# One hybrid-encoder layer on eight cores: reordering the program of its second stage, the halo, and the issue order of loads

**Trace summary.** One profiled execution on the slowest core, in us unless ns is written; L12 is line 12 of the kernel. 1 busy time (PEld: TensorE's weight loads), 2 busy tenths in 40 slices (PEclk: granted clock), 3 DMA queues, 4 the chain that ended last, 5 costly groups with the idle time before them and its releaser, 6 DMA issues.

```text
span 1041.2 us, 14108 instructions; the slowest of 8 cores (1017.4 to 1041.2 us)
## 1 busy us (share of the span) xinstructions
PE 887.6 (85%) x4852; PEld 475.0 (46%) x4852; DVE 436.6 (42%) x625; ACT 442.0 (42%) x651; POOL 180.3 (17%) x242
## 2 busy tenths in 40 slices
PE   1716999998998997946899996999879997999996
PEld 0313454554544543523455553555435553555553
DVE  5443255653545434422722464325632256315223
ACT  2273636748365474543430561325422364204311
POOL 9762012130211212000300130001300012001100
PEclk9957999999999998977899998999989998999998
DMA  9943349787795998048524557255852558245352
GB/s 209 288 119 55 101 81 114 159 102 125 159 114 96 133 232 223 2 111 263 195 82 162 195 174 263 95 190 167 219 230 89 173 187 283 99 162 167 103 176 99
DMA packets 61956, 161.23 MB, mean 155 GB/s; under 512 B 4544, under 2 KB 40768, under 8 KB 51648
## 3 DMA queue, kind: packets, MB, share of 16 engines
q1 hardware_dynamic: 48080, 137.83, 41.2%
q0 software_dynamic: 13808, 22.51, 17.5%
HBM read 165.40 MB, written 34.22 MB: 192 GB/s over the span
## 4 chain that ended last, share of the span: by engine, by line
PE 73%; DMA 13%; ACT 5%; DVE 4%; issue 3%; SPq 1%; POOL 0%; DVEq 0%; ACTq 0%; POOLq 0%
PE ps L472 20%; PE ps L451 15%; PE ps L301 14%; PE ps L360 11%; PE ps L380 6%; DMA xc<-gg_spill 4%; DMA yT<-xall 3%; PE ps L288 3%; PE ps L335 3%; DMA r<-w_in_a 2%; DMA r<-wup_b 2%; ACT hn L519 1%; DMA r<-yc_spill 1%; DVE ti L850 1%; ACT L489 1%
## 5 line engine op out<-in xcount | busy, mean ns | idle before, releaser
L451 PE MATMUL ps<-hn,r 128*128 128x424 bf16 (+1 forms) x1280 | 235.9, 344 | 25.6 <-DMA r<-wup_b 25.2
L472 PE MATMUL ps<-r 128*128 128x424 bf16 (+1 forms) x1280 | 237.8, 347 | 3.9 <-DVE r L1070 3.9
L451 PEld LDWEIGHTS ps<-hn,r 128*128 128x128 bf16 x1280 | 125.3, 98 | 131.0 <-issue 29.6
L472 PEld LDWEIGHTS ps<-r 128*128 128x128 bf16 x1280 | 127.0, 99 | 113.1 <-issue 13.6
L761 ACT ACTIVATE r<-ps 128x424 f32<-128x424 f32 (+1 forms) x160 | 81.4, 522 | 146.5 <-PE ps L451 129.8
L301 PE MATMUL ps<-hn,r 128*128 128x424 bf16 (+2 forms) x704 | 122.0, 336 | 21.1 <-DVE hn L919 12.1
L1070 DVE TENSOR_TENSOR r<-r 128x424 bf16<-128x424 f32 (+1 forms) x120 | 80.8, 684 | 131.2 <-ACT r L761 131.0
L1207 POOL TENSOR_TENSOR r<-r 128x424 bf16<-128x424 f32 (+1 forms) x40 | 43.4, 1086 | 511.3 <-ACT r L761 511.3
L360 PE MATMUL ps<-r 128*128 128x424 bf16 (+2 forms) x620 | 114.5, 346 | 0.0
L301 PEld LDWEIGHTS ps<-hn,r 128*128 128x128 bf16 x704 | 65.8, 101 | 76.7 <-issue 27.7
L360 PEld LDWEIGHTS ps<-r 128*128 128x128 bf16 x620 | 60.7, 98 | 53.5 <-issue 2.0
(11 more groups left out here) (113 smaller groups left out, 808.2 us busy)
## 6 DMA issues: line engine op xcount, KB each, us to landing
r<-wup_b SPq DMA_DIRECT2D x40, 1024.0 KB, 6.9
r<-wdn_b SPq DMA_DIRECT2D x40, 1024.0 KB, 5.4
xall<-xT SPq DMA_DIRECT2D x6, 1696.0 KB, 18.7
wup_b<-w_up POOLq DMA_DIRECT2D x8, 1024.0 KB, 12.1
wdn_b<-w_dn POOLq DMA_DIRECT2D x8, 1024.0 KB, 16.7
xall<-xT SPq DMA_DIRECT2D x4, 1680.0 KB, 10.6
yT<-xall SPq DMA_DIRECT2D x3, 1696.0 KB, 11.6
r<-w_in_b SPq DMA_DIRECT2D x4, 768.0 KB, 26.6
```

The costliest lines, as they stand in the source:

```text
L451: ins = e.matmul(b[:, :n], lhsT=wu[U % 4][:, k, mi * 128:(mi + 1) * 128], rhs=hn[:, k, :n], start=(k == 0), stop=(k == 7))
L472: ins = e.matmul(b[:, :n], lhsT=wd[U % 3][:, k, :], rhs=hT[:, k, :n], start=(k == 0), stop=(k == 31))
```

**Old kernel.**

| | us |
|---|---|
| median of three runs | 1041.0 (1040.78 to 1048.28) |
| the profiled execution | 1042.72 |
| its span on the slowest core (core 5) | 1041.2 |
| spans of the eight cores | 1017.4 to 1041.2 |
| TensorE busy (share of the span) | 887.6 (85%) |
| ScalarE busy | 442.0 (42%) |
| VectorE busy | 436.6 (42%) |
| GpSimd busy | 180.3 (17%) |
| moved by DMA | 161.23 MB, mean 155 GB/s |
| chain that ended last | TensorE 73%, DMA 13%, ScalarE 5%, VectorE 4% |

**Reference program.**

```python
hn = rmsnorm(x, norm_mix)
xr, gate, glu_v, glu_g = split(hn @ w_in, 4)          # 512 columns each, D_MODEL = 1024
xr_c = causal_dwconv(xr, width 4)
r, i = sigmoid(xr_c @ w_gate_r), sigmoid(xr_c @ w_gate_i)     # block-diagonal heads of 64
a = exp(-8 * r * softplus(-lambda)); b = sqrt(1 - a*a) * i * xr_c
h_t = a_t * h_{t-1} + b_t ;  y_rnn = h * gelu(gate)
v = glu_v * sigmoid(glu_g) ; vc = causal_dwconv(v, width 31)
y_conv = silu(layernorm(vc))
x = x + concat(rmsnorm(y_rnn), rmsnorm(y_conv)) @ w_out
x = x + square(relu(rmsnorm(x) @ w_up)) @ w_down      # D_FF = 4096
y = rmsnorm(x)
```

**Modification.** All computed values are the same. What changes is the order of the work on each engine and a few buffers.

1. Start: GpSimd builds diagonals 16 to 39 before it issues Wg and load_xp(1), and VectorE builds 0 to 15. VectorE's folds, xr_p(1) and gate_u(0) change places. ScalarE does exp_a(0) before folds 4 and 5, then the halo's square and rstd, sqrt_m(0), folds 6 and 7, and the first main square.
2. Halo: its square goes to a new buffer sqh, its normalised values to hnh (in xcb), its rstd row to rc_t, so the square of main chunk 0 no longer waits for the halo's GLU (p_glu 8). The halo's GLU and conv4(1) run behind xr_h(0).
3. Second stage: glu_h(i+1) and gates(i+1) run in turns, one j of each; ScalarE puts the gate tanh behind silu of the same j, under the SiLU set, and exp_a before rstd_k and rstd_p. stat_h(i+2) runs behind the first j of dwconv. ln_stats(3) runs behind conv4(5), conv4(6) ahead of rms_r(0).
4. Third stage: rms_r(c+1) and mix_r(c+1) come behind down tile 1, not 0. Up-weight loads 4 to 7 are issued before the last yc spill and the first three down-weight loads. load_gg(c+1) follows the y store at g = 4 at once; the wait for that store and load_x(c+1) come at g = 6.

The diff, without the tile list, the names and the copies of loops:

```diff
@@ tensor
-                stat(bank("sH", h), HALO if h == 0 else MCH[h - 1][1], hn, onesM, range(8)).then_inc(p_sh, 1)
+                stat(bank("sH", h), HALO if h == 0 else MCH[h - 1][1], sqh if h == 0 else hn, onesM, range(8)).then_inc(p_sh, 1)
...
             stat_h(0)
-            e.wait_ge(a_wb, 4)
-            e.wait_ge(v_wb, 4)
-            glu_h(0)
-            conv4(1)
             stat_h(1)
             for i in range(NM):
+                r = i + 1
                 if i > 0:
-                    conv4(i + 1)
+                    conv4(r)
+                if i == NM - 1:
+                    ln_stats(i - 1)
                 xr_h(i)
-                glu_h(i + 1)
-                gates(i + 1)
+                if i == 0:
+                    e.wait_ge(a_wb, 4)
+                    e.wait_ge(v_wb, 4)
+                    glu_h(0)
+                    conv4(r)
+                for j in range(4):
+                    glu_h(i + 1, [j])
+                    gates(r, [j])
                 gate_h(i)
...
+                dwconv(i, [0])
                 if i + 1 < NM:
                     stat_h(i + 2)
-                dwconv(i)
+                dwconv(i, [1, 2, 3])
                 if i + 2 < NP:
                     xr_p(i + 2)
                 if i == NM - 1:
+                    conv4(6)
                     rms_r(0)
-                ln_stats(i)
-            conv4(6)
+                if i != NM - 2:
+                    ln_stats(i)
...
-                    if m == 0 and more:
+                    if m == 1 and more:
                         rms_r(c + 1)
@@ scalar
                 if c > 0:
                     e.wait_ge(p_gate, 4 * c)
-                else:
-                    e.wait_ge(p_glu, 8)
...
-            fold_wb(4)
-            fold_wb(5)
             tables(SET_LN)
             for j in range(4):
                 exp_a(0, j)
+            fold_wb(4)
+            fold_wb(5)
+            square_h(0)
+            rstd_h(0)
+            sqrt_m(0)
             fold_wb(6)
             fold_wb(7)
-            sqrt_m(0)
-            square_h(0)
-            rstd_h(0)
+            square_h(1)
+            rstd_h(1)
...
                     if i > 0:
                         silu(i - 1, j)
+                    gate_tanh(r, j)
...
@@ vector
+            for i in range(16):
+                ins = e.tensor_scalar(out=Ddw[:, i, :], in0=ident[:], scalar1=cv(CV_DW + i), scalar2=0.5, op0=ALU.mult, op1=ALU.mult)
+            ins.then_inc(v_ddw, 1)
...
-                    if m == 0 and more:
+                    if m == 1 and more:
                         mix_r(c + 1)
@@ gpsimd
+            e.wait_ge(d_const, 32)
+            build_ddw(16, 40)
             e.dma_start(out=Wg[:].rearrange("p a b -> p (a b)"), in_=wg_d, max_dma_last_dim=4096).then_inc(d_wg, 16)
             load_xp(1)
-            e.wait_ge(d_const, 32)
-            build_ddw(0, 60)
+            build_ddw(40, 60)
             tail_x(0)
             e.wait_ge(v_wa, 8)
-            build_ddw(60, 92)
+            build_ddw(60, 76)
             square_a(0)
             load_xp(2)
-            build_ddw(92, 124).then_inc(g_ddw, 1)
+            build_ddw(76, 124).then_inc(g_ddw, 1)
@@ sync
-            e.wait_ge(v_yc, 4 * NM)
-            spill(yc_d, ycb, NM - 1, d_syc)
-            e.wait_ge(d_sgg, 16 * NM)
-            e.wait_ge(d_syc, 16 * NM)
-            e.wait_ge(d_sxr, 16 * NM)
-            e.wait_ge(d_cd, 128)
-            for U in range(3):
-                load_wd(U)
...
                     load_wu(8 * c + g + 4)
...
+                    if g == 3 and c == 0:
+                        e.wait_ge(v_yc, 4 * NM)
+                        spill(yc_d, ycb, NM - 1, d_syc)
...
+                        for U in range(3):
+                            load_wd(U)
                     if g == 4 and c > 0:
                         store_y(c - 1, 0, 8)
-                        if more:
-                            e.wait_ge(d_y[(c - 1) % 2], 16 * ((c - 1) // 2 + 1))
-                            load_x(c + 1)
                     if g == 4 and more:
                         load_gg(c + 1)
+                    if g == 6 and c > 0 and more:
+                        e.wait_ge(d_y[(c - 1) % 2], 16 * ((c - 1) // 2 + 1))
+                        load_x(c + 1)
```

More of the change, by code:

```diff
@@ L229, in build_program @@
                 tiles += t_statP(i + 2)
-            if i + 1 < NM:
-                tiles += t_statH(i + 2)
-            tiles += [(("dw", i, j), (a_sqc, 4 * i + j + 1)) for j in range(4)]
+            for j in range(4):
+                tiles += [(("dw", i, j), (a_sqc, 4 * i + j + 1))]
+                if j == 0 and i + 1 < NM:
+                    tiles += t_statH(i + 2)
             if i + 2 < NP:
@@ L728, in _ @@
                 tables(SET_LN)
+                for j in range(4):
+                    exp_a(r, j)
                 if i > 0:
@@ L732, in _ @@
                     rstd_p(i + 2)
-                for j in range(4):
-                    exp_a(r, j)
                 if i + 1 < NM:
@@ L1019, in _ @@
             carry(0)
-            norm_h(0)
-            for j in range(4):
-                glu(0, j)
-            for j in range(4):
-                conv_cast(1, j)
             norm_h(1)
@@ L1032, in _ @@
                 xr_h(i)
+                if i == 0:
+                    for j in range(4):
+                        glu(0, j)
+                    for j in range(4):
+                        conv_cast(r, j)
                 if i > 0:
```

82 lines of the change are left out of this document (53 added, 29 removed).

**Predicted.** TensorE, nearest its limit, was taken as the bound, with 153.6 us idle and low-clock time to gain. Gains 9 + 16.6 + 27.6 + 35 = 88.2 off 1041.2 gave 953, plus 2 for small waits: 955 us, range 944 to 982.

**Effect.** The kernel now needs 6.7% less time.

The changed kernel takes 973.4 us (median; 970.56 to 974.61) against 1041.5 of the kernel before on the same chip: a ratio of 0.933, with a 95% interval of 0.929 to 0.937. It is 6.7% faster. The forecast was 955 us, with 944 to 982 as its range. The profiled execution took 974.6 us, its slowest core 973.1.

A forecast was written before the change was run, and what follows sets the result against it.

The forecast's parts named there:

- the signs that were to show it wrong: Profile after: square_p(1) waited for beyond 39, wdn_b or gg waits, 32 GLU matmuls at 7 us or more, norm_h late.
- 15.5 + 18.9 = 34.4: Start: xP(1), issued about 15, lands 18.9 us later, so square_p(1) starts at 34.4 against 36.94, 2.5 gained.
- 2.7 lost: Start: bound if xP(1) lands as the slowest casting load, putting square_p(1) at 39.6; 8 gained at most if the fastest.
- the start gives nothing: Rival B, start: xP(1) is late and the 9 us gain goes, 964 us; chance 0.10.
- The halves I assumed: Start: with equal halves for two queues, the casting loads took about 9 of the first 20 us; w_in_a lands 7 sooner.
- The 25.2 us wait: Third stage, chunk 0, between up tiles 15 and 16: wait goes, 25.2 plus 2.4 of clock, gain 27.6; from below 17.6.
- 12.9 from gg plus 5.8 from the tile: Third stage, chunks 1 to 3: earlier gg and one down tile of cover exceed the 8.6 us wait; rms_r's part gives 35.
- Stage two to xr_h(4): Second stage: waits for gate tanh, main squares and a cast go, with 1.6 of low clock; 18.6 gained.
- the rival on the clock: Rival C, second stage: handovers at the interleaved columns bring the clock to its lower level, 1049 us; chance 0.02.
- between 0 and 6, I take 2: Second stage, iteration 3: the full DMA queue may take back the last squares' wait, the cast's 1.4 and the clock's 1.6.
- The 5.2 us there go: End of stage two: the 5.2 us wait at rms_r(0) goes, but turns into a longer wait of outproj(0) for yc.
- rival A: Casts and transfers take part: stage two gives 8, gg's part 18 of 35, down-weights 10 late; about 990 us; chance 0.20.

The follow-up runs named there:

- e1: The change with GpSimd issuing the casting loads Wg and xP(1) before any diagonal again, VectorE keeping its 16 diagonals: 962.6 us, ratio 0.9252.
- e2: The kernel before with only the late casting loads added: GpSimd builds 24 diagonals, then issues Wg and xP(1): 1050.5 us, ratio 1.0104.
- e10: The change with SyncE holding w_in_b loads 1 to 7, the halo and x(0) until xP(1) has landed: 954.6 us, ratio 0.9190.
- e9: The change with the yc spill and first three down-weight loads put back ahead of up-weight loads 4 to 7: 994.5 and 996.8 us, ratio 0.9577.
- e6: The change with the wait for the y store and load_x(c+1) ahead of gg again, rms_r staying behind down tile 1: 977.3 us, ratio 0.9401.
- e7: The change with rms_r and mix_r back behind down tile 0, gg staying early: 991.5 us, ratio 0.9536.
- e5: The change with the interleaving undone, GLU tiles first and then gates, all eight gate tanh late as before: 980.9 us, ratio 0.9432.
- e8: The change with e1 and e3 together, the last two w_down casts behind the last ln_sub, three up-weight tiles behind yc: 951.9 us, ratio 0.9154.
- e11: e8 with casting loads of x issued sooner, folds 4 and 5 on VectorE, folds 6 and 7 behind chunk 0's rstd: 945.0 us, ratio 0.9089.
- e12: e11 with the change's late casting loads and e10's hold of SyncE's loads until xP(1) has landed: 939.3 us, ratio 0.9019.
- e3: The change with the last iteration's load_x(1) issued behind load_yc(0), not ahead of load_xr(1): 968.2 us, ratio 0.9301.

**Why the prediction was right or wrong.**

The direction, and a result inside the range, were right; the number was 18 us too low, and two steps carry that. Of the signs that were to show it wrong, one came: TensorE waited for square_p(1) beyond 39.

- **The step that failed: "15.5 + 18.9 = 34.4" for square_p(1).** It began at 45.93. The time from issue to landing was read off a row of four loads, and the wrong one was taken: xP(1) of before is the slowest, 24.1, not the middle one, which alone is 5.2 us of the 11.5. It was then kept for a load issued 10 us later, and came out 9.1 longer still, 33.2 (e1, e2 and e10 bear out that the company does this). The text worked out that w_in_a would come 7 us sooner, and did not go on to ask what SyncE would then issue sooner: w_in_b and x(0), which go to the same engines as xP(1). The bound of "2.7 lost" was too tight; it was 9.0 lost against square_p(1) of before. The rival "the start gives nothing" named the right load, but not the size: -2.1 at gate_h(0).
- **The rest of the start's chain held.** From square_p(1) to xr_h(0) 44.1 us were forecast and 45.3 came (45.93 to 91.26); the halo's GLU and conv4(1) behind it cost 4.2 rather than 5.8. So 11.5 + 1.2 - 1.6 is the whole 11.1 us.
- **The halves I assumed.** The Trainium skill, DMA: Bandwidth & Descriptors, section on queues, rings and completion order, says that a DMA engine alternates between its queues packet by packet. Here xP(1), 0.83 MB, took 33.2 us while the stretches read 249 to 305 GB/s. Half of 275 GB/s would carry it in 6 us, an estimate; it had about a tenth of the traffic. This case's trace does not agree with equal halves in bytes, the form in which I used the rule, and it does not show packets one by one; the "would be the same by the page" of the forecast was idle, since neither number was of this situation.
- **The 25.2 us wait, right.** Gone, and with it the 2.1 of clock behind it (before, the 16 matmuls after the wait took 5.10, where 16 take 3.03). No wait for a down-weight came in its place. e9 shows 24 us.
- **rms_r, right in size, half wrong in cause.** On core 5 the four waits and their clock were 2.8 + 8.6 + 8.5 + 6.2 and about 9 more; the third stage as a whole gave 59.9, and 62.2 when outproj(0)'s 2.3 of low clock, which come from the wait ahead of it, are booked where they belong. 62.6 was forecast. It was forecast from core 5, whose waits were the longest of the eight; over the cores the same two stretches gave 49. And "12.9 from gg plus 5.8 from the tile", each of them nearly enough, is not how it is made: the tile alone suffices on four cores and leaves up to 2.8 us on four (e6), gg alone leaves 2.7 us and the low clock on all (e7).
- **Stage two to xr_h(4), the number right, in part by luck:** 19.0 against 18.6. The waits for gate tanh (e5: 7.6 with the rest in place), main squares and the cast are gone; for the last two that is read from the trace, no run undoes the new place of stat_h or ln_stats(3) alone. Two misses cancel. Waits of 2.2 us for square_p came in their place, with 1.7 of low clock behind the longer one, and nothing was booked for them; and the low clock of before was 4.8 us on core 5, where 1.6 was booked. The interleaved columns left no wait and no slow stretch (32 matmuls behind them take 5.90), so the rival on the clock did not happen. The Trainium skill, TensorE: Matmul & The Clock Gate, section on a second failure mode, has the clock swing where TensorE idles briefly between groups; here no such idle time arose, so this trace does not test it.
- **The mis-sized term: "between 0 and 6, I take 2" for the DMA queue.** It was 7.9 on core 5, and 2.3 of clock behind it; over the cores it was 3.2 and 2.0, within the stated bounds, so much of the miss is that the slowest core is the one hit worst. The mechanism was named, outproj(0) waits 6.5 for yc where about 9 was forecast, but a queue that is at its limit delays all that is in it: gg and with it rms_r (4.9), xr(1) and with it conv4(6) (3.9, and 2.5 of clock). "The 5.2 us there go" would not have held with an empty queue either: 2.3 stay in e8, e11 and e12. The net of stage two, 19.0 - 7.9 - 2.3 = 8.8, is near the lower bound of 8 that stood in the text, and is what rival A had for it; A's other two parts, the gg wait of the chunks and the down-weights late, did not come. e3 and e8 show that it is order, not amount: the same bytes in another order give it back.

But for the misread row, both misses are of one kind. I treated transfer times as properties of a load, and read them off the trace of before; the change altered what stood beside each.

**What to carry to other kernels.**

When an issue of a transfer is moved, list what every queue will now have sent by that moment, and by when the bytes of all of it are through; a landing time read from the old trace holds only for the old company. A bulk load that is needed late can be held on the landing of the small one that is needed first (one wait: 19 us against the change, 8 against e1, where the small load is simply issued first, and 6 from e11 to e12), and near a handover between stages the order of loads should be the order of their first uses. For a recurring short wait of the busiest engine, one tile of other work in front removed most of the wait and the clock loss behind it here, and was worth more than the earlier load (3.9 us lost without the load, 18.1 without the tile); the slowest core needed both. And read such a table on every core: the slowest core is slow for a reason of its own, which may be another one after the change.

**What the runs showed of the hardware.**

- A casting load of 0.83 MB on GpSimd's queue took 33.2 us from issue to landing with 6 MB of w_in_b, the halo and x(0) on SyncE's queue, and at most 16.9 with one w_in_b load there and the rest held back. It landed at 45.8, beside the last w_in_b load (issued 0.2 us before it, landed at 46.7).
- A transfer can hold the engine that issues it: SyncE stood 27.44 us at one issue (x(0)), with the DMA share at 0.90 to 1.05, and 19.40 at another (a load of 424 KB). What SyncE issues next is late by that too.
- Waits of 2.7 us ahead of rms_r left the clock low for the next 64 matmuls (13.31 against 11.63) in e7, while three of the four waits of 2.3 ahead of gate_h did not: 32 matmuls took 5.89, 5.89 and 5.84 behind them, and 7.52 behind the other. In e6 a wait of 2.79 on core 3 left the clock full (32 in 5.90), and one of 2.81 on core 1 did not (7.58).
- VectorE's 16 builds of diagonals took 3.50 us before and 5.59 after, with the same shapes; the second batch of 16 beside GpSimd's builds took 5.17:

```profile
4.99 5.59 DVE L1023 TENSOR_SCALAR Dr<-ident_s,cvec_s 128x128 bf16<-128x128 f32 x16
...
10.58 5.17 DVE L1028 TENSOR_SCALAR r<-ident_s,cvec_s 128x128 bf16<-128x128 f32 x16
```

GpSimd's builds ran beside them in both kernels, and took 0.44 us each there, and here 0.35 each for the first 24 (8.35) and 0.58 each for the next 20 (11.59). Against the kernel before it cost nothing: stat_p(0) starts at 19.61 instead of 19.73. But square_p(0) no longer waited for x: its second half had landed by 13.04, when ScalarE read it, and VectorE came to square_p(0) at 15.67 only, behind the diagonals. In e12, where the wait for square_p(0) is the longest left, that may be worth something; it was not tried, and neither was what changes the pace of the two engines.
